# Expert down weights issued from ScalarE's DMA queue, four at a time, and not from SyncE's

## The diff under test

SyncE's loop over the blocks issues gate/up loads only. The down loads of a block, except those of the first one, are issued by ScalarE, to its own DMA queue: all four one after the other, right after it has copied out the output of the block before. ScalarE's wait for that copy (`down_used` of all four slots) stands for the four waits that SyncE made. The expert's number is read from the table `blke` by ScalarE for each block.

```diff
--- before.py
+++ after.py
@@ -356,21 +356,10 @@
                     w_gu[0][bass.ds(e, 1), 128 * k:128 * k + 128, :].rearrange("a p n -> (a p) n")
                 sp.dma_start(ring[:, k, :], src).then_inc(w_arrived[k], 16)
 
-            def down_load(e, k):
-                src = w_down[0, e, 256 * k:256 * k + 256, :] if isinstance(e, int) else \
-                    w_down[0][bass.ds(e, 1), 256 * k:256 * k + 256, :].rearrange("a p n -> (a p) n")
-                sp.dma_start(ring[:, KT + k, :].rearrange("p (j n) -> p j n", j=2),
-                             src.rearrange("(j p) n -> p j n", p=128)).then_inc(w_arrived[KT + k], 16)
-
             def gu_loads(b, e):
                 for k in range(KT):
                     sp.wait_ge(sg["gu_used"], GU0 + 8 * b - 8 + k + 1)
                     gu_load(e, k)
-
-            def down_loads(b, e):
-                for k in range(4):
-                    sp.wait_ge(sg["down_used"], DOWN0 + 4 * b - 4 + k + 1)
-                    down_load(e, k)
 
             for k in range(4):
                 sp.sem_inc(w_arrived[KT + k], 16)
@@ -383,7 +372,9 @@
                 gu_load(0, k)
             sp.wait_ge(sg["conv_stored"], 48)
             for k in range(4):
-                down_load(0, k)
+                sp.dma_start(ring[:, KT + k, :].rearrange("p (j n) -> p j n", j=2),
+                             w_down[0, 0, 256 * k:256 * k + 256, :].rearrange("(j p) n -> p j n", p=128)) \
+                    .then_inc(w_arrived[KT + k], 16)
             sp.wait_ge(sg["mix_done"], 2 * NI)
             for k in (4, 5):
                 gu_load(0, k)
@@ -391,7 +382,6 @@
             gu_loads(1, 1)
             with sp.Fori(2, NE - 1) as b:
                 gu_loads(b, b)
-                down_loads(b - 1, b - 1)
 
             def expert(b):
                 return sp.value_load(blke[0:1, bass.ds(b, 1)], min_val=0, max_val=NE - 1)
@@ -401,10 +391,7 @@
             with sp.If(nb > NE):
                 with sp.Fori(NE - 1, nb - 1) as b:
                     gu_loads(b, expert(b))
-                    down_loads(b - 1, expert(b - 1))
-            down_loads(nb - 2, expert(nb - 2))
             gu_loads(nb - 1, expert(nb - 1))
-            down_loads(nb - 1, expert(nb - 1))
             sp.wait_ge(sg["prompt_stored"], 32)
 
 
@@ -1193,6 +1180,13 @@
                 act.wait_ge(sg["down_used"], DOWN0 + 4 * b + 4)
                 f(y_out, bank(4), ACT.Copy).then_inc(sg["y_ready"], 1)
 
+            def down_loads(b):
+                e = act.value_load(blke[0:1, bass.ds(b, 1)], min_val=0, max_val=NE - 1)
+                for k in range(4):
+                    act.dma_start(ring[:, KT + k, :].rearrange("p (j n) -> p j n", j=2),
+                                  w_down[0][bass.ds(e, 1), 256 * k:256 * k + 256, :].rearrange("a (j p) n -> p (a j) n", p=128)) \
+                        .then_inc(w_arrived[KT + k], 16)
+
             take_rows(0)
             take_rows(1)
             sigmoid(0)
@@ -1203,12 +1197,15 @@
             with act.Fori(1, nb - 2) as b:
                 sigmoid(b)
                 take_y(b - 1)
+                down_loads(b)
                 take_hidT(b)
                 take_rows(b + 2)
             sigmoid(nb - 2)
             take_y(nb - 3)
+            down_loads(nb - 2)
             take_hidT(nb - 2)
             take_y(nb - 2)
+            down_loads(nb - 1)
             sigmoid(nb - 1)
             take_hidT(nb - 1)
             take_y(nb - 1)
```

## What the kernel has to compute

```python
def _moe(x, w_router, b_router, w_gu, b_gu, w_down, b_down):
    ...
    def expert_block(args):
        xb, e = args
        gu = xb @ w_gu[e] + b_gu[e]            # w_gu[e]:   1024 x 2048, f32
        gate, up = gu[:, :D_FF], gu[:, D_FF:]
        gate = jnp.minimum(gate, SWIGLU_LIMIT)
        up = jnp.clip(up, -SWIGLU_LIMIT, SWIGLU_LIMIT)
        hmid = (up + 1.0) * gate * jax.nn.sigmoid(SWIGLU_ALPHA * gate)
        return hmid @ w_down[e] + b_down[e]    # w_down[e]: 1024 x 1024, f32
    ...
```

## The kernel as it stood

| what | value |
|---|---|
| time, median of 3 runs | 1383.92 us (1383.73 to 1384.69) |
| time of the profiled execution | 1385.16 us |
| its span in the profile | 1383.4 us |
| PE busy, share of the span | 1325.1 us, 96% |
| ACT busy, share of the span | 190.8 us, 14% |
| HBM read | 444.27 MB |
| gate/up loads (x256, 1024 KB), issue to landing, median | 17.3 us |
| down loads (x128, 1024 KB), issue to landing, median | 16.4 us |
| first down load of two blocks in a row, issued at | 748.92 and 778.75 us: one block is 29.83 us |

### Profiler output for the unedited kernel

One profiled execution on the slowest core, in us unless ns is written; L12 is line 12 of the kernel. 1 busy time (PEld: TensorE's weight loads), 2 busy tenths in 40 slices (PEclk: granted clock), 3 DMA queues, 4 the chain that ended last, 5 costly groups with the idle time before them and its releaser, 6 DMA issues.

```text
span 1383.4 us, 18869 instructions
## 1 busy us (share of the span) xinstructions
PE 1325.1 (96%) x7047; PEld 575.9 (42%) x7047; DVE 471.9 (34%) x984; ACT 190.8 (14%) x328; POOL 51.3 (4%) x139
## 2 busy tenths in 40 slices
PE   7899998998989999999999999999999999999995
PEld 6677775666343333333333333333333333333321
DVE  1054557454344332222332222332222333222334
ACT  2113521221311000000000000000000000000002
POOL 2000210200100000000000000000000000000000
PEclk9899899999989999999999999999999999999998
DMA  9243121825919999999999999999999999999993
GB/s 289 76 164 126 64 71 41 273 70 145 345 62 390 418 417 417 417 419 417 419 418 417 416 418 418 419 417 418 417 417 418 419 418 419 417 416 417 383 372 146
DMA packets 103987, 450.97 MB, mean 326 GB/s; under 512 B 11697, under 2 KB 20987, under 8 KB 71078
## 3 DMA queue, kind: packets, MB, share of 16 engines
q1 hardware_dynamic: 98516, 445.10, 80.4%
q10 hardware_dynamic: 5434, 5.36, 1.4%
HBM read 444.27 MB, written 6.26 MB: 326 GB/s over the span
## 4 chain that ended last, share of the span: by engine, by line
PE 67%; DVE 1%; issue 0%; ACT 0%; DVEq 0%
PE ps L929 31%; PE ps L954 17%; PE ps L907 7%; PE ps L887 6%; PE ps L901 2%; PE ps L915 1%; PE ps L895 1%; PE ps L924 1%; PE ps L947 1%; DVE x_tok L1709 0%; DVE x_tok L1683 0%; ACT proj L1194 0%; ACT proj L1190 0%; DVE proj L1668 0%; DVE proj L1665 0%
## 5 line engine op out<-in xcount | busy, mean ns | idle before, releaser
L929 PE MATMUL ps<-ring,proj 128*64 128x512 f32 x2048 | 465.7, 597 | 0.0
L929 PEld LDWEIGHTS ps<-ring,proj 128*64 128x64 f32 x2048 | 141.2, 137 | 255.9 <-issue 247.4
L954 PE MATMUL ps<-ring,proj 128*64 128x512 f32 x1024 | 245.0, 601 | 0.9 <-ACT proj L1190 0.9
L1683 DVE TENSOR_TENSOR x_tok<-x_tok,ps 96x512 f32<-96x512 f32 x192 | 122.8, 679 | 109.8 <-PE ps L907 109.8
L1658 DVE TENSOR_SCALAR proj<-ps 128x512 f32<-128x512 f32 x32 | 22.1, 691 | 403.4 <-PE ps L929 403.4
L954 PEld LDWEIGHTS ps<-ring,proj 128*64 128x64 f32 x1024 | 65.1, 136 | 150.9 <-issue 148.7
L907 PE MATMUL ps<-proj 64*96 64x512 f32 x384 | 105.8, 628 | 3.6 <-DVE x_tok L1683 2.8
L534 PE MATMUL ps<-feat,ring 128*128 128x288 f32 x384 | 99.5, 424 | 7.0 <-ACT proj L1050 5.6
L566 PE MATMUL ps<-feat,ring 128*128 128x288 f32 x384 | 103.5, 425 | 0.0
L887 PE MATMUL ps<-proj 96*64 96x512 f32 x384 | 89.9, 604 | 0.0
L534 PEld LDWEIGHTS ps<-feat,ring 128*128 128x128 f32 x384 | 76.3, 200 | 29.7 <-issue 6.1
(11 more groups left out here) (337 smaller groups left out, 877.6 us busy)
## 6 DMA issues: line engine op xcount, KB each, us to landing
ring<-in_w_gu SPq DMA_DIRECT2D x256, 1024.0 KB, 17.3
ring<-in_w_down SPq DMA_DIRECT2D x128, 1024.0 KB, 16.4
ring<-in_w_in SPq DMA_DIRECT2D x12, 2048.0 KB, 8.2
out<-states SPq DMA_DIRECT2D x1, 2048.0 KB, 8.7
ring<-in_w_oa SPq DMA_DIRECT2D x1, 2048.0 KB, 7.8
ring<-in_w_ob SPq DMA_DIRECT2D x1, 2048.0 KB, 9.2
ring<-in_w_out SPq DMA_DIRECT2D x1, 2048.0 KB, 9.1
out<-states ACTq DMA_DIRECT2D x1, 2048.0 KB, 9.5
```

The lines of the kernel that those rows point to most:

```text
L929: last = mm(bank(j // 2)[64 * (j % 2):64 * (j % 2) + 64, :], xgT[:, k % 4, k // 4, :], ring[:, k, 512 * j:512 * j + 512], start=False, sto ...
L954: last = mm(bank(4)[64 * j:64 * j + 64, :], hidT[:, k % 4, 64 * (k // 4):64 * (k // 4) + 64], ring[:, KT + k // 2, n:n + 512], start=False ...
L1683: tt(x, x, bank(5 + j)[0:TP, :], ALU.add).then_inc(sg["comb_taken"], 1)
```

## Measured

Slower: a run takes 2.4% more time than it did.

The changed kernel takes 1417.3 us (median of 4 runs, 1416.3 to 1418.09), against 1384.31 us for the kernel before in the same comparison. The ratio is 1.024, with a 95% interval of 1.0225 to 1.0255: slower by about 33 us. The profiled execution's span grew from 1383.4 to 1415.2 us, by 31.8 us.

A forecast was written before the change was run, and what follows sets the result against it. The prediction took TensorE, busy throughout the block stage, as the bound, with DMA engines also full. No work removed and all down loads in time gave sum zero: 1384 us, range 1382.5 to 1425.

The forecast's parts named there:

- the strongest other way: Block stage: queues alternate by row, down loads get a third, need 30 us; blocks about 33.5 us, 1490 us; slower overall 0.36.
- nothing would change: Whole kernel: predicted 1384 us, with chance 0.60 for the same time.
- the sum: Whole kernel: all down loads in time by some 5 us, total backlog as before, so change zero and 1384 us.
- TensorE sets the pace: Block stage from about 450 us: TensorE busy throughout at granted clock 1.00, 29.83 us per block, never waiting for weights.
- a gain has nowhere to come from: TensorE in the block stage: the change removes none of its work; faster was given chance 0.04.
- the transfers fall behind a little in each block: DMA in the block stage: 12 loads need 30.1 us against TensorE's 29.83, falling behind about 0.27 us per block.
- about 8 us of slack: Late in the stage: gate/up load lands 20.7 us after issue, slot read about 29 us after being freed.
- ScalarE has room for the four issues: ScalarE between output copies: idle from 786.75 to 795.02 us, so four down-load issues fit before its next copy.
- the late issue by itself is harmless inside the stage: Down loads issued together from about 787.5 us, not 778.75 to 786.65: gate/up backlog covers the gap, DMA engines don't starve.
- the queues take turns load by load: Both DMA queues in the stage: down loads get half of 418 GB/s, need 20 us, land by about 809 us.
- A margin of 5 us: Down loads in the stage: land by about 809 us, slots read from 805.3 to about 814; in time by some 5 us.
- the backlog as before: DMA in the block stage: the total backlog of loads stays as it was, contributing no change in time.

## Afterwards

### Why the prediction was wrong

The main cause of the 33 us: ScalarE's queue and SyncE's queue share the DMA engines by the number of rows. While both have work, each hands over about the same number of packets (756 and 740 in 20 us), but a down row has 4 KB and a gate/up row 8 KB, so the down weights get 2.94 of 8.35 MB, 35% of the bandwidth. Being issued late, four at once after the output's copy, the fourth load then lands up to 28.9 us after its issue, where TensorE needs it after some 25.7 us. The first 29 blocks after block 0 take 24.5 us longer by it (889.62 us for 865.16), some 21 us of that as waits for down weights. Inside the stage it takes both, the share and the late issue. With down rows of 8 KB for 4 KB, and the hidden features turned to match, the two queues got 1.06 and 1.08 MB in 5 us and the waits inside the stage vanished (1394.7 us in all). With 4 KB rows in ScalarE's queue, but each load issued as its slot comes free, blocks took 29.83 us up to block 25. With rows of 2 KB the share was 22% and the time 1580.5 us (one execution).

The other 9.2 us lie in the last two blocks, which were forecast at no loss. Block 30 has no gate/up matmuls between the copy of block 29's output and its own down matmuls, so down loads that are issued only after that copy (1346.48 us) come too late: TensorE waits 5.74 us, and the granted clock behind the wait is 0.50 (1353 to 1357 us), the lower of its two levels: four matmul records take 1.97 us where they took 1.03. The late issue does most of this: with SyncE issuing the loads as late, in its one queue, the wait was 4.18 us and the last two blocks took 8.6 us longer, in the profile of one of its longer executions (1394.8 us, median 1392.3). A second queue costs there as well without being late: with ScalarE issuing each load as its slot comes free the two blocks took 10.9 us longer, as their down loads shared with gate/up loads (32% of the bytes in 1310 to 1325 us). With 8 KB rows and the down loads of the last two blocks given back to SyncE, as early as before and in the order of use, the kernel took 1385.2 us, no longer than before within the interval (ratio 1.0007, 0.9996 to 1.0018).

The measured time lies inside the range, 1382.5 to 1425 us, but on the side of the strongest other way; that nothing would change was wrong. That the range holds it is luck: the sum gave 1384 us and the other way 1490 us, and no step of the working gave a time between. Point by point:

- That TensorE sets the pace, that no work is taken from it, and that a gain has nowhere to come from: right. Without waits a block takes 29.83 us before and after.
- That the transfers fall behind a little in each block, with about 8 us of slack at the end: right for the kernel before. The slack is small, though: with ScalarE issuing each load as its slot comes free it was used up, gate/up loads landed 28 us after issue in the last four blocks of the loop, and these took 30.1 to 30.2 us.
- That ScalarE has room for the four issues: right. They took 2.26 us from 579.67 on, and its next copy came 8.27 us after the end of the output's copy, as before the change.
- That the late issue by itself is harmless inside the stage: right. Issued late by SyncE, in one queue, blocks take 29.83 us, and the kernel 1392.3 us, with all of the loss in the last two blocks and behind them. That the same would hold for those last two blocks was wrong.
- That the queues take turns load by load, so that four down loads need 20 us: **this is the step that failed.** It was read from the landings of two loads of ScalarE's queue, 8.6 and 11.5 us after issue and 3.3 us apart. Those were loads of 96 rows of 4 KB beside gate/up rows of 8 KB, and their distance fits turns by row as well: 0.39 MB at the 0.46 MB in 4 us that their queue moved is 3.4 us. So the landings couldn't tell the two ways apart. The count of packets and MB of each queue does, and the trace before had it, for a few us. The queues of the kernel before between 352 and 356 us:

```profile
q1 hardware_dynamic: 141, 1.02, 75.9%
q10 hardware_dynamic: 128, 0.46, 32.6%
```

  Between 352 and 353 us alone it was 32 packets from each, 0.25 and 0.13 MB. A gate/up load of 1.05 MB takes 2.5 us at 418 GB/s, so loads that took turns as a whole would hardly mix as evenly within 1 us; and ScalarE's queue got 31% of the bytes in the 4 us, about a third and not half.
- That the sum is zero: wrong, by that step and by the end. A margin of 5 us on a load of 20 us holds only for a share of at least 0.40 or so (10 us of transfers in 25 us); the measured share was 0.35. Nor was the backlog as before: the median gate/up load landed 14.1 us after issue, for 17.3 before.
- The strongest other way, turns by row, was the right mechanism, but its size, about 3.7 us a block and 1490 us, was too high: the stage lost 24.5 / 29 = 0.84 us a block. In one block read in detail the down loads got about half of the bandwidth for the first 5 us after the issue (1.09 MB for 0.94 between 580 and 585 us), as the gate/up queue had little to hand over (135 packets for 275), and the fourth landed 27.9 us after its issue, not 30. A wait also seems to drain the gate/up backlog and so to help the next block: behind the wait that ended at 517.25 us the DMA engines moved only 147 GB/s (519.5 to 523 us), the next block took 29.84 us, and 11 of the 29 blocks took 29.83 or 29.84.

The Trainium skill, "DMA: Bandwidth & Descriptors", section "Queues, rings and completion order", says that an engine with work on several queue rows goes round robin between them at the granularity of packets. A packet there is a group of descriptors, while a packet that the profile counts here is one row. The nearly equal counts of rows (740 and 756; 148 and 145; 671 and 672) agree with turns that hold as many rows for either queue, and the bytes then followed the size of the rows; how many rows a turn holds, no run here shows.

### What to carry to other kernels

Moving part of a saturated stream of loads to a second queue gave no bandwidth here (409 GB/s for 418); it gave up the order in which loads are served, and the bandwidth was then shared by the number of rows, so the queue with the shorter rows got less. Before such a split, work out the landing of the last load at the share of row sizes (here 4 against 8 KB: a third), not at one half, and look at the end of the program, where no other block's work hides a late load, and the loads that are read next must not share with those that are read last. Keep loads in one queue in the order of use where the DMA engines are full, or give both queues rows of one length. To learn how two queues share, count the packets and MB of each in a window in which both have work; a few us of an earlier stage can be enough.

### What was not expected of the hardware

- A long wait of TensorE cost more than its length. Windows of the changed kernel during and behind the wait for the down weights of block 30 (us, busy us of each engine, PEclk, DMA share, GB/s):

```profile
1347.00:1353.00 6.00, 0.28 (x2) 0.00 (x0) 0.01 (x1) 0.60 (x1) 0.00 (x0) 0.90 0.97 382
...
1353.00:1357.00 4.00, 3.97 (x10) 0.81 (x12) 0.00 (x0) 0.00 (x0) 0.00 (x0) 0.50 1.02 402
```

  Behind 6 us almost without work the granted clock is 0.50 for these 4 us, 1.2 GHz in place of 2.4. Waits of 4.18, 5.28 and 5.74 us (late issue by SyncE; 8 KB rows; the changed kernel) lengthened block 30 by 5.8, 6.7 and 8.0 us. Behind the shorter wait of 3.25 us in block 2 of the changed kernel the granted clock stayed at 1.00 (517 to 523 us).
- The row size of one queue's loads moved the time of the whole kernel from 1580.5 us (2 KB, one execution) over 1417.3 us (4 KB) to 1394.7 us (8 KB), at the same bytes and the same order of issues.
